# Sparse attention: index columns projected first, index part beside the other columns, heads skewed by three places

### What is the reference?

```python
def dsa_mixer(proj, cos_a, sin_a, cos_i, sin_i):
    q, k, v, qi, ki, wi = jnp.split(proj, C_SPLITS, axis=-1)
    ... # partial_rope on q, k (32 of 128 channels of a head) and on qi, ki (16 of 64)
    wi = wi.astype(f32) * (IDX_HEADS ** -0.5 * IDX_DIM ** -0.5)
    topk = min(TOPK_MAX, L // 4)
    def block(args):
        logits = jax.nn.relu(jnp.einsum('bthd,bsd->bths', qib.astype(f32), ki))
        score = jnp.einsum('bths,bth->bts', logits, wb)
        score = jnp.where(causal[None], score, -jnp.inf)
        _, idx = lax.top_k(score, topk)
        ...
        s = jnp.einsum('btgrd,btjgd->btgrj', qg, k_sel).astype(f32) * (HEAD_DIM ** -0.5)
        s = jnp.where(valid[:, :, None, None, :], s, -jnp.inf)
        pr = jax.nn.softmax(s, axis=-1)
        o = jnp.einsum('btgrj,btjgd->btgrd', pr.astype(v.dtype), v_sel)

# in the layer:
mix = dsa_mixer(h @ c_w_in[j], cos_a, sin_a, cos_i, sin_i) @ c_w_out[j]
h = layer_norm(DN_ALPHA * h + mix, ln_g[i, 1], ln_b[i, 1])
```

### What does the change do?

- The columns are stored in another order (index queries, index key and weights, keys, values, queries), in tiles of 320, 264, 384, 384, 384 and 384. PSUM banks 0 to 3 serve the column tiles in turn; banks 4 to 7 serve transposes and index products.
- VectorE applies rope to the index columns after the second tile; TensorE transposes them inside the third tile, and makes the 16 index products in pairs inside the fourth and fifth tiles. The weighted sums and the top-64 rounds follow in VectorE's queue.
- GpSimd, without work in this stage before, applies rope to the keys and five query heads, makes three of the twelve low parts (128x1536), and normalises the exponentials of every head. VectorE applies rope to the last three heads.
- ScalarE copies all the transposed blocks out of PSUM.
- In a head, the masked read and the row maximum become one operation for each tile of rows (of the negated scores, with the minimum). Scores are made one head ahead of before, and transposing and output come one place later in the queues.
- Two counters (high parts, low parts) are kept apart in the other stages; their work is unchanged.

```diff
-C_TILE = 384
-C_SLOTS = 6
+C_WIDTH = [320, 264, 384, 384, 384, 384]
+C_SLOTS = len(C_WIDTH)
+C_FIRST = [sum(C_WIDTH[:_n]) for _n in range(C_SLOTS)]
...
+    score = k.arena[:, X0:X0 + 512].rearrange("p (t s) -> p t s", t=ST)
+    left = k.arena[:, X0 + 512:X0 + 1024].rearrange("p (t s) -> p t s", t=ST)
+    relu = k.arena[:, X0 + 1024:X0 + 2048].rearrange("p (n s) -> p n s", n=4)
+    pT = area(k, 0, 1024, b=2, c=ST)
...
+    keep = work(k, 2048, 512, t=ST)
...
+    POOL_LOWS = {(4, 0): 2, (4, 1): 3, (5, 0): 5}
...
+    def split_low(engine, n, half):
+        engine.wait_ge(w_high, high_before + 2 * n + half + 1)
+        return engine.tensor_tensor(w_part(n, 1)[:, rows(half)], by_chunk(slot(k, base + n), n)[:, rows(half)],
+                                    w_part(n, 0)[:, rows(half)].bitcast(F32), ALU.subtract)
...
+    def rope(engine, step, buffers, c0, heads, width, a0, half):
+        part = pr[:, :, c0:c0 + heads * width].rearrange("p t (h d) -> p t h d", d=width)
+        t1, t2 = part[:, :, :, 0:half], part[:, :, :, half:2 * half]
+        sin, cos = (trig[:, n, :, a0:a0 + half].unsqueeze(2).to_broadcast([P, ST, heads, half]) for n in range(2))
+        p = [x[:, 0:ST * heads * half].rearrange("p (t h d) -> p t h d", t=ST, d=half) for x in buffers]
+        step(engine.tensor_tensor(p[0], t1, cos, ALU.mult))
+        step(engine.tensor_tensor(p[1], t2, sin, ALU.mult))
+        step(engine.tensor_tensor(p[2], t2, cos, ALU.mult))
+        step(engine.tensor_tensor(p[3], t1, sin, ALU.mult))
+        step(engine.tensor_tensor(t1, p[0], p[1], ALU.subtract))
+        return engine.tensor_tensor(t2, p[2], p[3], ALU.add)
...
+    INDEX = [(qiT[:, h, :], WIDE + h * P) for h in range(4)] + [(kiT, None)]
+    PAIRS = [((kT[:, 0, :], QH * HD), (kT[:, 1, :], (QH + 1) * HD))] + [
+        ((qT[:, h, :], h * HD), (qT[:, h + 1, :], (h + 1) * HD)) for h in range(0, QH, 2)]
+    PAIR_BANK = (4, 5, 6, 7, 6)
...
-        for n in range(C_SLOTS):
-            if n >= 4:
-                pe.wait_ge(q["copied"], B["copied"] + 2 * (n - 3))
+        def columns(n, between=lambda kk: None):
+            if n >= 2:
...
                 if kk % 4 == 0:
-                    pe.wait_ge(w_split, w_before + 2 * n + kk // 4 + 1)
+                    if (n, kk // 4) in POOL_LOWS:
+                        pe.wait_ge(q["pool_put"], POOL_LOWS[n, kk // 4])
+                    else:
+                        pe.wait_ge(w_split, w_before + 2 * n + kk // 4 + 1 - sum(x < (n, kk // 4) for x in POOL_LOWS))
...
+        def turn_index(kk):
+            if kk != 5:
+                return
+            pe.wait_ge(q["vector_put"], 1)
+            for i, (_, at) in enumerate(INDEX):
+                for t in range(ST):
+                    src = ki2[:, t, :] if at is None else pr[:, t, at:at + P]
+                    last = pe.transpose(k.ps[:, 4 + i // 2, (i % 2) * S + t * P:(i % 2) * S + (t + 1) * P], src, k.ident)
+                if i % 2 or i == len(INDEX) - 1:
+                    last.then_inc(q["turned"], 1)
+
+        def index(i):
             t, h = i // IH, i % IH
-            if i >= 8:
-                pe.wait_ge(q["relu_put"], i - 7)
+            if i == 0:
+                pe.wait_ge(q["turned_put"], INDEX_TURNS)
+            if i >= 4:
+                pe.wait_ge(q["relu_put"], i - 3)
             r = ID * (h % 2)
-            pe.matmul(k.ps[:, i % 8, 0:P * (t + 1)], qiT[r:r + ID, h // 2, t * P:(t + 1) * P], kiT[r:r + ID, 0:P * (t + 1)],
+            pe.matmul(k.ps[:, 4 + i % 4, 0:P * (t + 1)], qiT[r:r + ID, h // 2, t * P:(t + 1) * P], kiT[r:r + ID, 0:P * (t + 1)],
                       start=True, stop=True).then_inc(q["index_done"], 1)
...
+        def index_early(kk):
+            if kk >= 3:
+                index(2 * (kk - 3))
+                index(2 * (kk - 3) + 1)
+
+        def index_late(kk):
+            if kk < 3:
+                index(10 + 2 * kk)
+                index(11 + 2 * kk)
...
+        def turn_pair(i):
+            for j, (_, at) in enumerate(PAIRS[i]):
+                for t in range(ST):
+                    last = pe.transpose(k.ps[:, PAIR_BANK[i], j * S + t * P:j * S + (t + 1) * P], pr[:, t, at:at + P], k.ident)
+            last.then_inc(q["turned"], 1)
...
-                pe.wait_ge(q["score_read"], B["score_read"] + h - 1)
+                pe.wait_ge(q["score_read"], B["score_read"] + 2 * (h - 1))
...
+        columns(0)
+        columns(1)
+        columns(2, turn_index)
+        columns(3, index_early)
+        columns(4, index_late)
+        pe.wait_ge(q["relu_put"], ST * IH)
+        pe.wait_ge(q["pool_put"], 4)
+        turn_pair(0)
+        turn_pair(1)
+        columns(5)
+        pe.drain().then_inc(k.slot_freed, C_SLOTS)
+        pe.wait_ge(q["pool_put"], 6)
+        turn_pair(2)
+        pe.wait_ge(q["copied"], B["copied"] + ST * C_SLOTS)
+        pe.wait_ge(q["turned_put"], INDEX_TURNS + 2)
         scores(0)
-        skewed(QH, lambda h: scores(h + 1) if h + 1 < QH else None, turn, outputs)
+        scores(1)
+        pe.wait_ge(q["vector_put"], 2)
+        turn_pair(3)
+        pe.wait_ge(q["turned_put"], INDEX_TURNS + 3)
+        turn_pair(4)
+        pe.wait_ge(q["turned_put"], INDEX_TURNS + 5)
+        for h in range(QH + 3):
+            if 1 <= h < QH - 1:
+                scores(h + 1)
+            if 2 <= h < QH + 2:
+                turn(h - 2)
+            if h >= 3:
+                outputs(h - 3)
         pe.wait_ge(q["o_put"], B["o_put"] + QH)
...
+        def copies(n):
+            for t in range(ST):
+                act.wait_ge(q["column_done"], B["column_done"] + 2 * n + t + 1)
+                for c0, c1, to, at, factor in PLACES:
+                    a0, a1 = max(c0, C_FIRST[n]), min(c1, C_FIRST[n] + C_WIDTH[n])
+                    if a0 < a1:
+                        last = act.activation(to[:, t, at + a0 - c0:at + a1 - c0],
+                                              k.ps[:, 2 * (n % 2) + t, a0 - C_FIRST[n]:a1 - C_FIRST[n]], ACT.Copy, scale=factor)
+                last.then_inc(q["copied"], 1)
+
+        def relus(first, last):
+            for i in range(first, last):
+                t = i // IH
+                act.wait_ge(q["index_done"], i + 1)
+                if i >= 4:
+                    act.wait_ge(q["relu_used"], i - 3)
+                act.activation(relu[:, i % 4, 0:P * (t + 1)], k.ps[:, 4 + i % 4, 0:P * (t + 1)],
+                               ACT.Relu).then_inc(q["relu_put"], 1)
+
+        def pair_put(i):
+            act.wait_ge(q["turned"], INDEX_TURNS + i + 1)
+            for j, (to, _) in enumerate(PAIRS[i]):
+                last = act.activation(to, k.ps[:, PAIR_BANK[i], j * S:(j + 1) * S], ACT.Copy)
+            last.then_inc(q["turned_put"], 1)
...
-        PLACES = ((0, 1280, pr, 0, 1.0), (1280, 1536, v, 0, 1.0), (1536, 1536 + W + ID, pr, WIDE, 1.0),
-                  (1536 + W + ID, C_IN, wi, 0, IH ** -0.5 * ID ** -0.5))
...
+        copies(0)
+        high(2)
+        copies(1)
+        high(3)
+        for b in range(INDEX_TURNS):
             act.wait_ge(q["turned"], b + 1)
-            for j in range(2):
-                if 2 * b + j < len(BLOCKS):
-                    last = act.activation(BLOCKS[2 * b + j][0], k.ps[:, b, j * S:(j + 1) * S], ACT.Copy)
-            last.then_inc(q["turned_act"], 1)
-        for i in range(ST * IH):
-            t = i // IH
-            act.wait_ge(q["index_done"], i + 1)
-            if i >= 4:
-                act.wait_ge(q["relu_used"], i - 3)
-            act.activation(relu[:, i % 4, 0:P * (t + 1)], k.ps[:, i % 8, 0:P * (t + 1)], ACT.Relu).then_inc(q["relu_put"], 1)
+            for i in range(2 * b, min(2 * b + 2, len(INDEX))):
+                last = act.activation(INDEX[i][0], k.ps[:, 4 + b, (i % 2) * S:(i % 2 + 1) * S], ACT.Copy)
+            last.then_inc(q["turned_put"], 1)
+        copies(2)
+        high(4)
+        relus(0, 10)
+        copies(3)
+        relus(10, 16)
+        high(5)
+        copies(4)
+        pair_put(0)
+        pair_put(1)
+        copies(5)
+        for i in range(2, 5):
+            pair_put(i)
...
             for t in range(ST):
-                act.activation(s[:, h % 4, t, :], s[:, h % 4, t, :], ACT.Exp, bias=m[:, 2 * (h % 2) + t:2 * (h % 2) + t + 1],
-                               accum_out=m[:, 4 + 2 * (h % 2) + t:5 + 2 * (h % 2) + t]).then_inc(q["exp_done"], 1)
+                act.activation(s[:, h % 4, t, :], s[:, h % 4, t, :], ACT.Exp, scale=-1.0, bias=neg(h)[:, t:t + 1],
+                               accum_out=total(h)[:, t:t + 1]).then_inc(q["exp_done"], 1)
...
-        skewed(QH, exponentials, None, output)
+        for h in range(QH + 3):
+            if h < QH:
+                exponentials(h)
+            if h >= 3:
+                output(h - 3)
...
+        lows(2, 0)
+        lows(2, 1)
         dve.wait_ge(q["sin_done"], B["sin_done"] + 2)
-        for n in range(2, C_SLOTS):
-            lows(n)
```

(159 more changed lines are left out.)

38 lines of the change are left out of this document (6 added, 32 removed).

### Where does the old version spend its time?

How to read it: one execution, slowest core, us unless ns; L and a number is a source line. 1 busy time by engine, 2 the same in 40 slices (tenths; PEclk the granted TensorE clock), 3 DMA queues, 4 the chain that set the end, 5 groups by cost and what they waited for, 6 DMA issues and landing times.

```text
span 2780.0 us, 35471 instructions
## 1 busy us (share of the span) xinstructions
PE 2239.8 (81%) x14966; PEld 1409.8 (51%) x14966; DVE 867.0 (31%) x1379; ACT 593.1 (21%) x963; POOL 181.5 (7%) x183
## 2 busy tenths in 40 slices
PE   6978676667777666677766799988999999859998
PEld 2944311222221222222122399865998899846996
DVE  5534200000000000000000177375555544474444
ACT  1411100000000000000000054302444444433443
POOL 0010000000000000000000097042000000000000
PEclk9987856665555666555566699999999999979999
DMA  6043599999999999999999935421654355132550
GB/s 235 1 170 138 236 425 425 425 425 426 425 426 425 425 425 425 425 425 426 425 425 426 385 141 186 176 84 46 273 181 170 152 189 182 65 129 96 189 180 16
DMA packets 80437, 754.26 MB, mean 271 GB/s; under 512 B 9864, under 2 KB 10025, under 8 KB 16937
## 3 DMA queue, kind: packets, MB, share of 16 engines
q1 hardware_dynamic: 77200, 748.19, 66.0%
q10 hardware_dynamic: 3160, 5.00, 0.6%
HBM read 752.11 MB, written 1.05 MB: 271 GB/s over the span
## 4 chain that ended last, share of the span: by engine, by line
PE 52%; DMA 38%; DVE 6%; ACT 1%; issue 1%; POOL 0%; DVEq 0%; POOLq 0%; ACTq 0%; SPq 0%
DMA ring<-in_w_up 19%; DMA ring<-in_w_gate 19%; PE ps L1284 18%; PE ps L1295 8%; PE ps L999 3%; PE ps L440 2%; PE ps L790 2%; PE ps L1023 2%; PE ps L1572 2%; PE ps L1916 2%; PE ps L1784 2%; PE ps L1231 1%; PE ps L1599 1%; PE ps L1008 1%; PE ps L1774 1%
## 5 line engine op out<-in xcount | busy, mean ns | idle before, releaser
L999 PE MATMUL ps<-ring,arena 128*32 128x352 f32 x3072 | 471.6, 764 | 174.3 <-DMA ring<-in_w_gate 90.9
L1284 PEld LDWEIGHTS ps<-hsplit,w 128*128 128x128 f32 x4224 | 517.6, 192 | 6.2
L1284 PE MATMUL ps<-hsplit,w 128*128 128x256 f32 x4224 | 520.3, 283 | 0.0
L999 PEld LDWEIGHTS ps<-ring,arena 128*32 128x32 f32 x3072 | 112.4, 154 | 524.5 <-DMA ring<-in_w_up 187.7
L1052 DVE TENSOR_TENSOR arena<-arena,ps 128x352 f32<-128x352 f32 x32 | 15.2, 518 | 823.8 <-ACT arena L1041 823.8
L1041 ACT ACTIVATE arena<-ps 128x352 f32<-128x352 f32 x32 | 13.1, 461 | 1157.2 <-PE ps L999 1157.2
L1295 PE MATMUL ps<-w,hidsplit 128*128 128x512 f32 x1056 | 255.3, 391 | 0.0
L1357 DVE TENSOR_TENSOR w<-ring,w 128x1024 fp32r<-128x1024 f32 x176 | 228.7, 1303 | 43.7 <-ACT w L1318 43.7
L1295 PEld LDWEIGHTS ps<-w,hidsplit 128*128 128x128 f32 x1056 | 193.0, 188 | 36.6
L999 PE MATMUL ps<-work,arena 128*32 128x352 f32 x1024 | 159.4, 773 | 48.9 <-DMA work<-in_w_gate 24.5
L1318 ACT ACTIVATE w<-ring 128x1024 fp32r<-128x1024 f32 x176 | 184.2, 1051 | 0.0
(11 more groups left out here) (381 smaller groups left out, 2259.0 us busy)
## 6 DMA issues: line engine op xcount, KB each, us to landing
ring<-in_w_gate SPq DMA_DIRECT2D x96, 1408.0 KB, 35.1
ring<-in_w_up SPq DMA_DIRECT2D x96, 1408.0 KB, 35.9
ring<-in_ffn_w SPq DMA_DIRECT2D x88, 1536.0 KB, 6.4
work<-in_w_down SPq DMA_DIRECT2D x64, 1536.0 KB, 37.2
ring<-in_w_down SPq DMA_DIRECT2D x32, 1536.0 KB, 35.8
work<-in_w_up SPq DMA_DIRECT2D x32, 1408.0 KB, 32.8
work<-in_w_gate SPq DMA_DIRECT2D x32, 1408.0 KB, 32.9
ring<-in_w_down SPq DMA_DIRECT2D x32, 1024.0 KB, 35.3
```

The lines of the kernel that those rows point to most:

```text
L999: last = pe.matmul(k.ps[32 * g:32 * g + CAP, 2 * w + half, 0:FH], xe[:, kk, :], slot(k, base + n)[:, g * FG + half * FH:g * FG + (half + 1 ...
L1284: last = pe.matmul(k.ps[:, 4 + c % UNROLL % 4, w * S:(w + 1) * S], k.w13[:, b, w, i, kk, :], k.hsplit[:, j, kk, :], start=(kk == 0 and n = ...
```

### What were the times without the change?

| what | before |
|---|---|
| time, median of 3 runs | 2780.63 us |
| time of the profiled execution | 2781.84 us |
| its span | 2780.0 us |
| TensorE busy | 2239.8 us (81%) |
| VectorE busy | 867.0 us (31%) |
| ScalarE busy | 593.1 us (21%) |
| GpSimd busy | 181.5 us (7%) |
| granted TensorE clock, mean | 0.785 |

### What was expected?

A serial passage between projection and heads was taken to set the end, with VectorE's chain ending last after the change. 22 us there plus 2.5 in the heads, about 25 us, gave 2755 us, range 2744 to 2766.

### Did it help?

Faster: a run takes 1.1% less time than it did.

The changed kernel takes 2752.36 us (median of 4 runs, 2750.72 to 2755.65), beside 2781.64 us of the kernel before (4 runs, 2777.97 to 2783.7) in the same comparison. The ratio is 0.9893, 95% interval 0.9879 to 0.9907: 29.3 us faster. The profiled execution took 2750.72 us.

A forecast was written before the change was run, and what follows sets the result against it.

The forecast's parts named there:

- a serial passage: Between projection's end (2438.3) and first scaled scores (2475.67): rope, 30 transposes, 16 index products, top-64 rounds, 37.3 us, TensorE mostly idle.
- the first exponential would come about 22 us earlier: Stage ahead of the heads: running the index part under the projection brings the first exponential forward by about 22 us.
- The tail behind it: After VectorE's rope, before the first exponential: two transpose-and-copy steps, about 3 us, and a table load, some 4 more than before.
- GpSimd's subtractions take 4.6 us each: During the projection: GpSimd's 128x1536 subtractions, estimated at 4.6 us each from 1538 ns for 128x512, ready about when columns need them.
- stalls cost 2 us: In projecting the columns: an allowance of 2 us for stalls, stated with GpSimd's subtractions.
- about 5 us of transposes and 5 of index products: Work added to TensorE's queue under the projection: about 5 us of transposes and an estimated 5 of index products.
- the end at 2446: End of projecting with the index work in TensorE's queue: near 2446, against 2438.3 before; VectorE's chain ends later, about 2450.
- the heads would give 2.5 us: The 8 heads: TensorE's 2.4 us a head sets the pace instead of 2.84, giving 3.5 us, less 1 us.
- the deeper skew: In the loop of the heads: a cost of 1 us, taken off the 3.5 us gained by pace.
- VectorE's busy time, 18.57 of 23.4 us: In the 8 heads before the change: VectorE busy 18.57 of 23.4 us, 2.84 us a head.
- The strongest way to the other side: GpSimd and VectorE slow each other, two column tiles held up, heads over 3 us each: 2787 us; slower given 0.02.
- the sum: Whole kernel: 22 us before the first exponential plus 2.5 in the heads, about 25 us; what follows unchanged.

### Why was the prediction right, and where a size was off?

**The main cause of the outcome.** The kernel became 29.3 us faster (2781.64 to 2752.36 us) because the index part of the attention (its transposes, products, weighted sums and most of the top-64 search) runs under the projection of the other columns. The stretch from the projection's first product to the first exponential fell from 88.5 to 66.3 us. With the overlap alone undone, and all else of the change kept, the kernel took 2768.82 us and the stretch 81.5 us: 15.2 of the 22.2 us are the overlap's own. The other 7.0 were not undone by themselves. By the trace of that kernel, the index products start 10.9 us sooner behind the projection than before (2.3 us against 13.2), since rope and 20 transposes no longer stand ahead of them, and about 4 us of that come back behind the rounds.

**Point by point.**

- That a serial passage set the end, and that the first exponential would come about 22 us earlier: it came 22.2 us earlier within the stage. The chain was the one forecast: scores summed, two halves of the top-64 search with a subtraction between them, rope of three heads, then transposes, copies and a table load. But that 22 came out so closely is in part luck. Counted from the start of the stage, VectorE's rope was forecast to end after 61.2 us (2450 less 2388.8) and ended after 62.2 (2449.57 less 2387.34), 1.0 us later. The tail behind it, forecast at some 4 us more than the 1.65 us between the rounds and the first exponential before, was 4.0 us in all, only 2.4 more. The two errors nearly cancel.
- That GpSimd's subtractions take 4.6 us each and that stalls cost 2 us: this was mis-sized, without effect. They took 3.51 us each, and TensorE's trace has no stall in the columns (busy all of the 34.06 us from 2395.00 and of the 8.04 from 2429.06). It was through with them at 2443.9 us, not 2446. It was not the last to arrive: VectorE's rounds were.
- That TensorE gets about 5 us of transposes and 5 of index products: these two terms and the end at 2446 do not agree, as 2438.3 with both is 2448.3, and 2450.3 with the stalls. Only 18 of the 30 transposes lie ahead of the end of the columns. The projection with everything laced into it took 56.5 us against 49.5, so 7.0 more, of which the index products are 4.3 and their transposes 1.1.
- That the heads would give 2.5 us (3.5 by pace, less 1 for the deeper skew): this is the term that was mis-sized. They gave 6.0 us, 25.3 to 19.3. Two things were wrong in it. The pace was taken from TensorE's busy time per head, 2.4 us, which held products at the lower clock and the overlapped ends of pipelined ones; its real work in a head is 0.86 + 0.44 + 0.87 = 2.17 us, and that became the pace. And the deeper skew did not cost 1 us. Put in alone, on the heads of before behind the new front (all of the stage ahead of the heads), it saved 1.5 us, about 1.0 of it while the loop empties (4.9 us from the last copy of the steady part against 5.9). The fused read put in alone saved 1.9 us, both together 4.5, and the normalising by GpSimd another 0.9. The 0.6 us left is the difference between the old heads behind the old front and behind the new one.
- That VectorE's busy time, 18.57 of 23.4 us, bounded the heads before: it did. With the old heads behind the new front VectorE has no gap, and a head takes the same 2.84 us.
- The strongest way to the other side, heads at over 3 us each by GpSimd, did not come: GpSimd's operations took 0.93 us and not 1.5. But such a pace was near. With the skew back at two places a head takes 3.43 us and the heads 31.2, though the kernel still took 2765.64 us, far from that rival's 2787. GpSimd itself works 1.85 us in a head; what was slow is the loop that it closes, which the sum had not looked at.

**What the sum missed.** 22.2 + 6.0 = 28.2 us are in the stage, against a forecast of 22 + 2.5, rounded to 25. So 3.5 us of the miss are the heads' and 0.2 the stretch ahead of them. The trace of before has its stage 1.5 us later, and 0.9 us more behind it. Kernels that share all of the program there differ by as much, so these are not put down to the change.

### What carries over to other kernels?

Where a long projection feeds several consumers, put the columns of the longest serial chain first and lace that chain's small products into the products of the rest. What bounds it then is the chain's own engine, so look at the first moment at which that engine can start, not at the work removed. Moving a step to an idle engine that is slower helps only if the queues are deep enough. Here moving 1.83 us of work a head to an idle engine cost 8.4 us (31.2 against 22.8) in queues of the old depth and order, and gave 0.9 us (19.3 against 20.2) in the new ones. For the pace of a loop take the starts of one instruction in successive turns, at full clock, and not busy time over the whole stretch.

### What did the hardware show?

VectorE and GpSimd blocked each other for whole instructions. The weighted sums over 128x128 are the same in the changed kernel and in the one with the overlap undone. In the first they run while GpSimd subtracts, in the second after it is done. The view of that line, changed kernel first (minimum, median and maximum ns):

```profile
L2170 DVE SCALAR_TENSOR_TENSOR arena<-arena x14: 350/483/3372, 2418.6 to 2430.0; 128x128 f32<-128x128 f32 x7, 128x256 f32<-128x256 f32 x7
```

```profile
L2173 DVE SCALAR_TENSOR_TENSOR arena<-arena x14: 351/418/485, 2442.3 to 2449.4; 128x128 f32<-128x128 f32 x7, 128x256 f32<-128x256 f32 x7
```

One sum of about 350 ns took 3372 ns, nearly the 3507 of one subtraction by GpSimd. The timeline of the changed kernel has the two side by side:

```profile
2414.83 6.96 POOL L1909 TENSOR_TENSOR w_low<-ring,c_high 128x1536 fp32r<-128x1536 f32 x2
```

```profile
2416.80 1.66 DVE L2170 SCALAR_TENSOR_TENSOR arena<-arena,work 128x128 f32<-128x128 f32 x1 [8.11 <-ACT arena L2077]
2418.57 6.10 DVE L2170 SCALAR_TENSOR_TENSOR arena<-arena 128x128 f32<-128x128 f32 x7
```

The first sum starts inside GpSimd's first subtraction and ends at 2418.46, about when that does. The sums that follow take 6.10 us for 7, against 3.08 in the kernel before. The Trainium skill, in "SBUF — State Buffer", section "SBUF: two separate sides", says that a VectorE operation with two inputs in SBUF and a GpSimd operation that reads SBUF take a shared pair of ports as an exclusive lock for the whole instruction, and that the later one is held up entirely. The trace agrees, with 3372 against 350 ns. In the other direction one of GpSimd's rope operations, started at 2437.47 inside VectorE's subtraction (2437.10 to 2439.00), took 1.78 us, where its neighbours took 0.39. The sums' delay did not reach the end: the products in between were paced by TensorE until 2429.06, and the last sum began 1.0 us later. The other clash did, by a little. VectorE's subtraction beside that rope operation took 1.90 us, where the same one takes 1.75 in the kernel with the overlap undone, and it stands in the chain of waits.

In the heads the two engines are busy together without any such sign. GpSimd's 16 operations took 924 to 927 ns each, and VectorE's copies out of PSUM 689 ns, against 686 before. There VectorE's operations beside them have at most one input in SBUF, and the same section of that page holds only those with two, or in a two-port mode, to be in conflict. The trace agrees.

GpSimd's multiplication of 128x256 by a scalar for each row took 926 ns, VectorE's 350, a factor of 2.6. Its subtraction of two tensors of 128x1536 took 3507 ns against 1784, a factor of 2.0, and less for each element of a row (2.3 ns) than the 1538 ns for 128x512 from an earlier stage (3.0 ns), by which I had sized it.
